# 461 repeated waits ahead of PE's first products, in a one-layer step kernel

### What does this kernel compute?

```python
def mixer(u, ...):
    x_l, g_l, z, xbc, dt_raw = jnp.split(u @ w_in, SPLITS, axis=-1)
    ...                      # two recurrent branches
    return jnp.concatenate([y_l, y_s], axis=-1) @ w_out, ...

def hmoe(v, ...):            # top-1 of 4 groups, then top-2 of its 8 experts
    ...
    def expert_block(args):
        xb, e = args
        hb = jax.nn.silu(xb @ w_gate[e]) * (xb @ w_up[e])
        return hb @ w_down[e]
    ...

def reference(...):
    mp, ms = ada_mod(c_prompt, w_ada, b_ada), ada_mod(c_sample, w_ada, b_ada)
    ...
    xp = layer_norm(alpha * xp + mp[:, 2] * op, ln1_g, ln1_b)
    vp = modulate(xp, mp[:, 3], mp[:, 4])
    f = hmoe(jnp.concatenate([vp, vs], axis=0), ...)
    xp = layer_norm(alpha * xp + mp[:, 5] * f[:n_p].reshape(xp.shape), ln2_g, ln2_b)
    ...
```

### Which lines change?

PE waits for the identity 276 times where it waited once, and 185 times more between its wait for `cs` and the first products. GpSimd's count never falls, so every repeat finds its condition met. The change's own description says that the expert loop in PE's program then begins at instruction 130 modulo 256, where it began at 156.

```diff
             @block.tensor
             def _(pe):
-                pe.wait_ge(gpsimd_once, IDENT_MADE)
-
-
+                for _ in range(276):
+                    pe.wait_ge(gpsimd_once, IDENT_MADE)
                 pe.wait_ge(vector_once, CS_READY)
+                for _ in range(185):
+                    pe.wait_ge(gpsimd_once, IDENT_MADE)
                 for k in range(KT):
                     mm = pe.transpose(PS[:, 6, 9 * k:9 * k + 9], cs[:, k * P:(k + 1) * P], ident[0:9, 0:9])
                 mm.then_inc(tensor_once, 1)
```

### What did one profiled run look like?

One profiled execution on the slowest core, in us unless ns is written; L12 is line 12 of the kernel. 1 busy time (PEld: TensorE's weight loads), 2 busy tenths in 40 slices (PEclk: granted clock), 3 DMA queues, 4 the chain that ended last, 5 costly groups with the idle time before them and its releaser, 6 DMA issues.

```text
span 1507.0 us, 38110 instructions
## 1 busy us (share of the span) xinstructions
PE 1344.3 (89%) x13487; PEld 1012.2 (67%) x13487; DVE 969.8 (64%) x1720; ACT 572.9 (38%) x886; POOL 284.1 (19%) x325
## 2 busy tenths in 40 slices
PE   4899999999999999799999639998899899999864
PEld 4788989899888889578588525554455455555421
DVE  6565563958999998888687674554444453452549
ACT  4232332535555555832122104343334243241532
POOL 4000002211000000200000013443344233443310
PEclk8899999999999999899999759999999999999987
DMA  9666615644333334942323857999999999979783
GB/s 297 177 223 224 204 42 174 208 142 145 115 114 114 119 122 144 335 123 71 100 76 96 340 218 310 375 412 413 410 410 412 402 385 406 382 307 416 285 309 154
DMA packets 145043, 365.88 MB, mean 243 GB/s; under 512 B 16072, under 2 KB 94976, under 8 KB 117192
## 3 DMA queue, kind: packets, MB, share of 16 engines
q1 hardware_dynamic: 126072, 308.72, 55.0%
q0 software_dynamic: 18320, 54.08, 10.1%
q10 hardware_dynamic: 576, 2.10, 0.4%
HBM read 324.06 MB, written 45.63 MB: 245 GB/s over the span
## 4 chain that ended last, share of the span: by engine, by line
PE 30%; DMA 16%; DVE 7%; issue 3%; SPq 1%; DVEq 1%; ACT 1%; ACTq 0%; POOLq 0%
DMA ring<-in_w_up_dram 14%; PE PS L2110 10%; PE PS L2241 9%; PE PS L2259 5%; PE PS L2250 1%; DVE big L2311 1%; PE PS L2141 1%; PE PS L2176 1%; DMA ring<-in_w_down_dram 1%; DVE ring L2712 1%; PE PS L2229 1%; DVE ring L2717 1%; PE PS L2133 1%; DVE ring L2726 1%; DVE big_end L2323 1%
## 5 line engine op out<-in xcount | busy, mean ns | idle before, releaser
L934 PE MATMUL PS<-big 128*128 128x344 f32 x2592 | 427.4, 325 | 6.0 <-DVE big L1174 3.4
L934 PEld LDWEIGHTS PS<-big 128*128 128x128 f32 x2592 | 415.9, 191 | 15.6 <-issue 10.9
L2241 PE MATMUL PS<-ring,arena 128*32 128x256 f32 x5248 | 306.7, 387 | 0.5 <-DVE arena L2598 0.5
L2241 PEld LDWEIGHTS PS<-ring,arena 128*32 128x32 f32 x5248 | 163.9, 111 | 118.2 <-issue 19.6
L2042 ACT ACTIVATE ring<-ring 128x1024 f32 x124 | 124.0, 1049 | 96.2 <-PE PS L2241 52.6
L2259 PE MATMUL PS<-ring,arena 128*32 128x256 f32 x2624 | 157.1, 380 | 2.3 <-DVE arena L2610 1.0
L1881 POOL DMA_INDIRECT f_d<-arena,scur x82 | 102.4, 1249 | 285.8 <-ACT arena L2022 224.1
L2598 DVE COPY arena<-PS 128x256 f32<-128x256 f32 x82 | 34.8, 425 | 176.8 <-PE PS L2229 126.0
L2259 PEld LDWEIGHTS PS<-ring,arena 128*32 128x32 f32 x2624 | 82.2, 110 | 65.1 <-DVE arena L2610 13.1
L2654 DVE COPY ring<-ring 128x4096 f32 x31 | 71.0, 2292 | 57.2 <-PE PS L2259 57.1
L1873 POOL DMA_INDIRECT arena<-v_d,icur x84 | 95.4, 1136 | 58.2 <-DVE icur L2614 33.3
(11 more groups left out here) (473 smaller groups left out, 1825.9 us busy)
## 6 DMA issues: line engine op xcount, KB each, us to landing
ring<-in_w_gate_dram SPq DMA_DIRECT2D x32, 2048.0 KB, 8.9
ring<-in_w_up_dram SPq DMA_DIRECT2D x32, 2048.0 KB, 14.8
ring<-in_w_down_dram SPq DMA_DIRECT2D x32, 2048.0 KB, 7.7
arena<-in_w_ada_dram SPq DMA_DIRECT2D x16, 1024.0 KB, 6.5
arena<-in_w_in_dram SPq DMA_DIRECT2D x20, 512.0 KB, 7.9
upper<-in_w_ada_dram SPq DMA_DIRECT2D x8, 1024.0 KB, 11.9
upper<-in_w_in_dram SPq DMA_DIRECT2D x16, 512.0 KB, 3.9
arena<-acs_d SPq DMA_DIRECT2D x8, 1024.0 KB, 4.8
```

The costliest lines, as they stand in the source:

```text
L934: mm = pe.matmul(PS[:, 3 * b + a, 0:CU], wss[b][:, i, k, :], us[:, j, k, a * CU:(a + 1) * CU], start=(k == 0 and (i, j) == PARTS[0]), stop ...
L2241: mm = pe.matmul(PS[32 * g:32 * g + 32, 3, 0:FH], xT[b][:, c, CAP * q:CAP * q + CAP], wcur[:, w:w + FH], start=(q == 0 and c == 0), stop=( ...
```

### How long did it take before?

| | |
|---|---|
| median of 3 runs | 1515.11 us |
| the three runs | 1515.59, 1508.09, 1515.11 us |
| profiled execution | 1508.64 us |
| its span | 1507.0 us |
| granted TensorE clock, mean | 0.947 |
| PE busy | 1344.3 us (89%), 13487 products |
| VectorE busy | 969.8 us (64%) |
| ScalarE busy | 572.9 us (38%) |
| DMA of code ("instruction" queues q8, q14) | 46 and 29 packets, 0.75 and 0.24 MB |
| longest share of the chain that ended last | PE 30%, DMA 16% |

### What was expected?

It took DMA at 405 GB/s to bound 250 us of the loop and PE the next 230 (226.8 busy). Loop 0 plus front 3 gave +3 us: 1518 us, range 1509 to 1527.

### What happened to the run time?

The kernel now needs 1.2% more time.

| | before | after |
|---|---|---|
| median | 1508.37 us (10 runs, 1505.46 to 1515.59) | 1528.84 us (10 runs, 1524.56 to 1532.34) |
| ratio | | 1.0124, 95% interval 1.0102 to 1.0146: slower, by less than 2% |
| profiled execution, its span | 1508.64, 1507.0 us | 1528.61, 1526.7 us |
| instructions in the profile | 38110 | 38340 |
| code packets on q8 | 46 | 47 |

What follows compares the result with a forecast made beforehand.

Steps and rivals of the forecast that it cites:

- +3 us: Whole kernel: the forecast slowdown, 0 from the loop plus 3 us from the front; slower had a chance of 0.23.
- The path: Front: met waits behind PE's input delay its first products; VectorE can take 1.44 us, and little behind takes up the rest.
- its 2.8: Front, ahead of PE's first products: 185 met waits at 15 ns cost 2.8 us, less 1.4: 1.4 us late.
- the price of a met wait: Front: no row prices it; 15 ns taken, at most 27 ns from an expert-loop unit of 5.97 us.
- its two estimates: Front: 185 waits at 15 ns make it 1.4 us late, all 461 at 27 ns 4.9 us; 3 us taken.
- the loop's new place: Expert loop: its place in PE's code should be worth nothing; both units take 5.97 us, with no gap at the jump back.

### Why was the prediction wrong?

**The outcome.** The kernel became 1.24% slower, 20.5 us by the medians, where the prediction had +3 us. The cause is 185 wait instructions between the wait for `cs` and PE's first products: they kept PE from those products for 20.1 us, 109 ns each, although every condition was met. When the same 230 additional instructions were placed where PE sits idle anyway, with the loop at the same new place, the kernel took 1509.85 us beside 1509.03, ratio 1.0003 (0.9988 to 1.0017).

**The path was right.** The prediction said that the waits behind `cs` delay the first products, that VectorE has 1.44 us to spare, and that the rest goes through to the end. With the measured 20.1 us in place of its 2.8 that sum gives 20.1 - 1.4 = 18.7; VectorE was late by 18.4. At every product from there on PE was between 15.5 and 21.8 us later, and 19.7 at the last. VectorE's share was shown by a run in which it copied those first products only behind its normalisation. PE's first products were as late (27.9 us), but the last tile of normalised rows was transposed at 44.0 us instead of 51.2. That kernel took 1519.24 us where one with the old order took 1528.65; with four runs each, the size of this gain is rough.

**The term that was mis-sized** is the price of a met wait: 15 to 27 ns were taken and 109 measured. The prediction had divided a unit of the loop, 5.97 us, by the 217 instructions that it counted there. The division itself holds: the trace has 429 instructions of PE in a turn of two units, 28 ns each. The step that failed is to call this mean the most that an instruction can cost. Nearly all of the 429 are products and weight loads, and of one that is a wait their mean says nothing. The trace of the kernel before had the price, outside the views that the prediction read: there are 14 pairs of consecutive wait instructions of one condition each on PE, and the median distance of their starts is 126 ns. The instructions with two conditions stand 106 ns apart (mean 109), so an instruction is paid, not a condition.

**The count was right by one of its two estimates, by luck.** The prediction had two: 185 instructions behind `cs` cost time, or all 461. In the program as built there are 230 instructions more, 45 of them ahead of `cs` and 185 behind. These 185 hold two conditions each, about half of them from the repeats that the source has ahead of `cs`. With half as many repeats, 138 and 92, 92 instructions stand behind and took 9.8 us, and the kernel was 0.78% slower (0.53 to 1.02), so the cost goes with the number. A fixed cost of the longer code is excluded by the run with the instructions in idle time.

**No cost of the loop's new place was found, as predicted.** The change moved the start of the loop from instruction 156 to 130 within its block of 256. With all the waits and the loop put back to 156 by 26 more instructions in idle time, the kernel still took 1528.65 us beside 1506.52, ratio 1.0155 (1.0118 to 1.0192). With the waits in idle time, the loop at 130 gave 1.0003 (0.9988 to 1.0017) and at 156 1.0026 (1.0011 to 1.0042); a difference of 0.2% between the two places is neither shown nor excluded. The reason stands in the trace after: between 961 and 1450 us the queue of PE's code moves no packet, though it moved 47 in the whole run, so the loop fetches no code at all, and a unit takes 5.97 us as before. The Trainium skill, "Runtime: NRT & Kernel Launch", section "Instruction fetch mechanics", says that code comes in blocks of 256 instructions, that PE's memory for it holds 2048, and that a taken branch whose target is not in the "current 2-page window" has to fetch it. A loop of 429 instructions from place 130 or 156 reaches into three blocks, so by that rule its jumps back should fetch; the trace has 38 turns there and 0 packets, and does not agree. It agrees with a loop that fits into 2048.

**What is open.** Between 18.4 us at the front and 20.5 in the medians lie 2 us. In the profiled execution after, one unit at the start of the loop ran its 64 products in 5.99 us instead of 3.66, with a granted clock of 0.76 over those 10 us (a mean of 2.4 and 1.2 GHz) behind 2.94 us of idle time. It does not go with the place of the loop: with the waits in idle time such a unit took 5.35 us with the loop at 130 and at 156. What decides whether the clock falls there was not followed, nor was it where it fell near 340 us in the run with half the waits, which lost 4.6 us there. A first try at the waits in idle time took 1514.97 us beside 1506.52 (1.0047), with 35 of them one wait too late. Its trace shows 1.9 us for these, and the rest of the 8.5 us was not explained; with the 35 moved, on another chip, nothing was left of it. The base was off as well: the prediction started from 1515.11 us, the median of three runs, and ten runs gave 1508.37.

### What carries over to other kernels?

A wait whose condition is met is not free: on PE it takes 0.11 us of issue time, so price it by the distance of two consecutive waits in the trace and never by the mean of a busy loop. Padding, or any instruction without work, belongs in front of a wait that is long anyway, and the idle time to trust is the one named for exactly that instruction: placed one wait too late, 35 such instructions showed as 1.9 us of idle time. When an early step slips, look at which queue stands behind it: an engine that waits for a small result first holds back independent work, and moving that small copy behind the work brought the last tile 7.2 us forward and gave back some 9 of 22 us by the medians of four runs each.

### What did the runs show of the hardware?

- PE's wait instructions with met conditions start 106 ns apart by the median and 109 by the mean, though each is recorded as 51 ns long; 45, 92 and 185 of them took 4.8, 9.8 and 20.1 us.
- An instruction with two conditions takes no longer than one with a single condition (106 beside 126 ns from start to start).
- An fp32 product of the loop that is one call in the source is two products and two weight loads (64 for 32 calls), while a transpose of 128 x 128 is one of each (2 for 2). They are instructions, not doubled records. Where single ones prevail in the kernel before (187 to 315 us), PE's code queue moves a packet of 16384 bytes for every 256 of PE's records on the mean; where over half of the records are of the double kind (711 to 753 us) it is 256 again.
- A loop of 429 PE instructions ran its turns without loading code: 0 packets in 38 turns.
- Where waits stand in the source is not where they end up: 276 repeats ahead of another wait became 45 instructions ahead of it with 89 conditions, and nearly all the others shared the instructions behind it.
